# Moving the routing stages of a PEER expert layer to earlier chunks, and one wait of the value loads

**Trace summary.** The page is one execution under the profiler, slowest core; times in us unless marked ns, Lnnn a source line. Parts: engine busy times, 40 slices in busy tenths (PEclk is TensorE's granted clock), DMA queues, the critical chain, the costliest instruction groups (busy, mean ns, idle before and its releaser), DMA issues. The chain is left out here.

```text
span 3643.8 us, 52499 instructions
## 1 busy us (share of the span) xinstructions
PE 3473.3 (95%) x17778; PEld 3032.8 (83%) x17778; DVE 2596.9 (71%) x5086; ACT 1415.9 (39%) x2400; POOL 1650.4 (45%) x1144
## 2 busy tenths in 40 slices
PE   7988998999999999999988989899999999999999
PEld 5566887999999988888874768789999999888887
DVE  7855341588999668888788553406899995788886
ACT  4245333434343433333332544334344444333332
POOL 3731524486767632222156325144767675322221
PEclk8989999999999999999989899999999999999999
DMA  4103313598999999999630033136889999999996
GB/s 148 32 24 108 101 47 103 197 317 286 351 309 334 306 382 377 353 350 356 242 112 22 24 119 108 46 104 207 306 304 346 323 318 319 390 364 352 356 350 231
DMA packets 337918, 858.46 MB, mean 236 GB/s; under 512 B 36896, under 2 KB 157088, under 8 KB 334240
## 3 DMA queue, kind: packets, MB, share of 16 engines
q1 hardware_dynamic: 227104, 536.89, 43.9%
q0 software_dynamic: 73728, 268.47, 19.3%
q10 hardware_dynamic: 36864, 50.35, 3.7%
HBM read 743.37 MB, written 112.20 MB: 235 GB/s over the span
## 5 line engine op out<-in xcount | busy, mean ns | idle before, releaser
L1885 POOL DMA_INDIRECT t_stages<-in_peer_v,t_idx x256 | 258.3, 1009 | 726.4 <-DVE pair L2096 710.8
L1872 POOL TENSOR_TENSOR t_ul<-t_u,t_uh 128x1024 fp32r<-128x1024 f32 x168 | 403.1, 2399 | 206.7 <-ACT t_uh L1789 206.2
L2131 PE MATMUL pair<-h_high,t_uh 128*128 128x384 f32 x1376 | 472.9, 344 | 12.2 <-PEq L119 12.2
L2166 PE MATMUL pair<-h_high,t_ah 128*128 128x512 f32 x1536 | 474.5, 390 | 4.9 <-DVE h_high L2085 4.9
L2166 PE MATMUL pair<-t_v_early,t_ah 128*128 128x512 f32 x1536 | 473.3, 389 | 0.4 <-DVE t_v_early L2085 0.4
L2131 PE MATMUL pair<-h_low,t_uh 128*128 128x384 f32 x1376 | 462.0, 336 | 0.0
L2131 PE MATMUL pair<-h_high,t_ul 128*128 128x384 f32 x1376 | 461.6, 336 | 0.0
L297 POOL TENSOR_TENSOR x_w_low<-x_w_raw,x_w_high 128x512 fp32r<-128x512 f32 x128 | 175.7, 1381 | 438.9 <-ACT x_w_high L290 233.7
L2166 PEld LDWEIGHTS pair<-h_high,t_ah 128*128 128x128 f32 x1536 | 288.7, 188 | 66.5 <-issue 6.9
L2166 PEld LDWEIGHTS pair<-t_v_early,t_ah 128*128 128x128 f32 x1536 | 287.9, 188 | 61.8 <-issue 2.3
L1799 ACT ACTIVATE t_act<-pair 128x384 f32<-128x384 f32 x256 | 125.8, 491 | 532.1 <-PE pair L2131 529.1
(11 more groups left out here) (436 smaller groups left out, 8122.9 us busy)
## 6 DMA issues: line engine op xcount, KB each, us to landing
t_u<-in_peer_u SPq DMA_DIRECT2D x256, 512.0 KB, 5.2
t_stages<-in_peer_v SPq DMA_DIRECT2D x256, 512.0 KB, 5.5
acts<-t_act ACTq DMA_DIRECT2D x256, 192.0 KB
gates<-t_stages SPq DMA_DIRECT2D x96, 512.0 KB, 7.7
t_stages<-acts SPq DMA_DIRECT2D x256, 192.0 KB, 5.6
t_stages<-gates SPq DMA_DIRECT2D x32, 768.0 KB, 8.1
t_u<-gates SPq DMA_DIRECT2D x32, 768.0 KB, 7.9
p_w_raw<-in_peer_wq SPq DMA_DIRECT2D x64, 256.0 KB, 3.0
```

Source lines behind the costliest of these rows:

```text
L1872: e.tensor_tensor(ul[n % U_SLOTS], u[:, n % U_SLOTS, :, :], uh[n % U_SLOTS].bitcast(F32), ALU.subtract).then_inc(u_split, 1)
L1885: e.indirect_dma_start(value_slot[j % V_SLOTS], None, v_rows, bass.IndirectOffsetOnAxis(ap=idx[:, j:j + 1], axis=0)).then_inc(value_got[j ...
L2131: mm = e.matmul(out, a[n % U_SLOTS][:, q, :], b[:, 1:TT, q, :], start=(q == 0 and m == 0), stop=(q == KT - 1 and m == 2))
L2166: mm = e.matmul(k.bank[2 * t + half][:, :], l[:, s, (t - 1) * P:t * P], r[s][:, half * 512:(half + 1) * 512], start=(begins and m == 0), s ...
```

**Timings so far.**

- time, median of 3 runs: 3643.78 us (3642.1 to 3645.53)
- profiled execution: time, span: 3645.53 us, 3643.8 us
- mean granted TensorE clock: 0.977
- TensorE busy: 3473.3 us (95%)
- VectorE busy: 2596.9 us (71%)
- ScalarE busy: 1415.9 us (39%)
- GpSimd busy: 1650.4 us (45%)
- chain that ended last: TensorE 30% of the span, L2131 15%, L2166 14%

**Computes.**

```python
def peer_ffn(h, w_query, sub_keys, u_tab, v_tab):
    q = (h @ w_query).reshape(B, L, PEER_HEADS, 2, PEER_HALF)
    s = jnp.einsum('blhtd,htnd->blhtn', q, sub_keys)
    s1, i1 = lax.top_k(s[:, :, :, 0], PEER_TOPK)
    s2, i2 = lax.top_k(s[:, :, :, 1], PEER_TOPK)
    cand_s = s1[..., :, None] + s2[..., None, :]        # 16 x 16 pairs
    cand_i = i1[..., :, None] * PEER_NKEYS + i2[..., None, :]
    top_s, pos = lax.top_k(cand_s, PEER_TOPK)
    idx = jnp.take_along_axis(cand_i, pos, axis=-1)
    gate = jax.nn.softmax(top_s, axis=-1)
    ...
    u = u_tab[i_blk]
    a = jax.nn.gelu(jnp.einsum('tkd,td->tk', u, h_blk))
    return jnp.einsum('tk,tkd->td', g_blk * a, v_tab[i_blk])
```

**Modification.** It moves START, the chunk in which each tile's spreading begins, from 33, 67, 101 to 30, 63, 96. The schedule by which gathers are placed begins at 12 instead of 15, and the first six gathers all stand behind split 15 instead of behind splits 14 to 16. The stores of the gates are tied to START and move with it; the last half of tile 3 is stored at one piece a chunk (chunks 117 to 124) instead of four pieces in three chunks (122 to 127). The loads of value chunks 4 to 7, each of which waited for one act store, stand behind the wait for all act stores and all gate stores.

```diff
-    START = {1: 33, 2: 67, 3: 101}
+    START = {1: 30, 2: 63, 3: 96}
...
         def dot_times():
-            times, at = [], 15.0
+            times, at = [], 12.0
...
         def gather_after(j):
-            return 14 + j // 2 if j < R_SLOTS else math.ceil(times[j - R_SLOTS] + 1) + 2
+            return 15 if j < R_SLOTS else math.ceil(times[j - R_SLOTS] + 1) + 2
         def store_after(t, half, piece):
             if half == 0:
                 return START[t] + 13 + piece
-            return START[t] + 21 + (2 * piece if t < TT - 1 else piece * 3 // 4)
+            return START[t] + 21 + (2 * piece if t < TT - 1 else piece)
...
                 load_gates(0, 1)
-                for n in range(RING, BODY):
-                    e.wait_ge(a_stored[n % A_SLOTS], 16 * (n // A_SLOTS + 1))
-                    chunk(0, n, False)
                 for slot in range(A_SLOTS):
                     e.wait_ge(a_stored[slot], 16 * (NKEY // A_SLOTS))
                 e.wait_ge(stored[1], 16 * (PIECES - 1) * (TT - 1))
+                for n in range(RING, BODY):
+                    chunk(0, n, False)
                 with e.Fori(0, TURNS - 1) as turn:
```

**Predicted.** VectorE's routing was taken to set the pace of the expert-score loop, where TensorE hardly waits otherwise. Over two layers, 34 us lost there, less 6 for gathers and 3 for the value loop, gave +25 us: 3668 us, 3652 to 3682.

**After the run.** New time over old: 1.0169, so slower.

The changed kernel takes 3701.57 us (median; 3696.98 to 3708.14) against 3642.94 us before: a ratio of 1.0169, 95% interval 1.0141 to 1.0197, some 59 us slower. The forecast was 3668 us, with a range of 3652 to 3682.

The account below looks back on a forecast made before the run.

Parts of the forecast that it names:

- the term of the u loop: Expert-score loop: waits for t_sel and five more chunks (20.8 us) behind tile 3's, +17 us per layer, +34 in two.
- TensorE waits for t_sel where it was asked for sooner: Transposes in the expert-score loop: waits of about 8.8 us for tile 1, about 4.2 us more each for tiles 2 and 3.
- a sooner t_sel: Last routing result in the expert-score loop: t_sel of tile 3 comes about 4 us earlier than 1150.
- Gathers set earlier give 3 us per layer back: VectorE's three routes: earlier gathers shorten waits for rows (5.2 us in tile 1's), net -3 us per layer.
- The value loop gains 1 to 2 us per layer: Value loop's start, where TensorE waited 2.5 us: stores that end sooner may gain 1 to 2 us per layer.
- the late loads have room: Value loads 4 to 7, held until all acts are stored, have some 10 us of room before chunk 4.
- chance of 0.85 for slower: Whole kernel: slower 0.85, within 0.2% 0.08, faster 0.07.
- Slack in the chain (3.7 us here): Tile 1 before the change: t_sel ready at 804.9 us, TensorE came at 808.6, so 3.7 us spare.

**Why the prediction had the direction right and the size wrong.**

The main cause of the 59 us is the earlier START. Moving START alone, with nothing else of the change, made the kernel 1.18% slower (1.01% to 1.35%), some 43 us: VectorE's routing result came no sooner, so TensorE waited for it three times a layer, ran at half its clock after each wait, and had five more chunks to do behind the last one. Of the rest, the place of the value loads is worth some 8 us: with loads 4 to 7 back in their place the two value loops were 3.0 and 5.3 us shorter. That kernel was some 13 us faster in all, with overlapping intervals, and 4.4 us of its profile lay in the first u loop, ahead of these loads. The step of the forecast that failed is the term of the u loop, put at +17 us per layer and measured at 27.0.

**TensorE waits for t_sel where it was asked for sooner: right.** The forecast took three waits per layer, of 8.8, 4.2 and 4.2 us. The waits for t_sel were 4.9, 4.1 and 4.2 us, and waits of 4.8 us for late splits stood ahead of the first. With 34 chunks kept between tiles and all three moved by three chunks, two of the three waits vanished and the kernel took 3678.34 us, 1.08% above the kernel before.

**The size of the u loop's term: wrong, +17 us per layer against 27.0 measured (26.0 and 25.5 with START alone).** The term was five chunks behind the last wait, 20.8 us, less about 4 us for a sooner t_sel. The five chunks were right. Two things were not.

1. The idle time was priced as idle time only. The changed kernel's TensorE, idle for 4.8 us, then showed a granted clock of 0.53 over the next 6.2 us, where before it was 1.00: 1.2 GHz instead of 2.4. With idle matmuls put into the same waits, the clock stayed at 1.00 and the stretch from the first t_sel to the loop's end shrank from 514.3 and 514.7 us to 508.1 and 507.6, though TensorE did more. That is 6 to 7 us per layer, for three waits, which the forecast put at nothing. The Trainium skill, page "TensorE: Matmul & The Clock Gate", section "Loop structure matters more than you think", says that whether matmuls stay warm is determined by the loop nest, and shows a wait between matmuls after which they run cold. This trace agrees: the transposes behind the waits took 417 to 421 ns instead of 272 to 273.

2. The forecast let tile 3's t_sel come about 4 us sooner, since VectorE, which had stood 4.4 us for the transposes of tile 1, would no longer have to. That such a gain carries through to the next tile is right: in the first layer of the kernel with the value loads back in their place, tile 1's transposes came 132.8 us after the loop's start and tile 2's 303.4, both 2.5 us sooner than before (135.3 and 305.9). But the gain needs t_sel of tile 1 where it was, at 131.5 us from the loop's start. In the changed kernel it came at 135.1, and the transposes at 135.2, as late as before; nothing was gained.

The sum of the measured loop: each period behind a wait got longer by the slow clock, so that tile 3's transposes came at 480.5 us instead of 476.4. From there to the loop's end it was 146.0 us before and 168.9 after: five chunks at 4.16 us are 20.8, and 2.1 more is slow clock. So 4.1 + 2.1 = 6.2 us of slow clock and 20.8 us for the chunks are the 27.0 us that the loop lost.

**Gathers set earlier give 3 us per layer back: wrong.** VectorE's waits for rows while it routed tile 1 went from 5.2 us in three times to 6.2 in one. That is only 1.0 us of the 3.6 by which t_sel of tile 1 came later. The stretch from the end of tile 0's route to t_sel of tile 1, in the kernel before and in the changed one (length, then VectorE's busy time and its instructions):

```profile
730.76:804.90 74.14, 68.54 (x257) 1.00 0.97 327
726.46:804.30 77.84, 71.22 (x257) 0.97 0.92 318
```

The same 257 instructions were busy 2.7 us longer. With START alone and the old gather schedule they were busy 74.8 us, with 2.4 us of waits for rows, and t_sel came at 135.0 us in the first layer and 132.2 in the second. So the later t_sel is not shown to come from the gathers; the last section has the rows of one instruction that took longer. What the gathers did do shows at the splits. All six first gathers, and a seventh that had to wait for a dot, stood ahead of one split in GpSimd's program, so that splits were late at chunks 16 to 20. With START put back and all else as changed, which was some 22 us slower than before, the late split of chunk 16 alone took 5.3 us of the first layer (9.44 us from one chunk's gelu to the next one's instead of 4.16). In the change they were nearly free, because the wait for t_sel that follows was there anyway: with START alone that wait was 11.8 us and with the change 4.9, and the u loops differ by 1.0 and 1.5 us. Costs ahead of the same wait do not add up.

**The value loop gains 1 to 2 us per layer, the late loads have room: half right.** With START alone the value loop took 523.7 and 522.6 us instead of 525.9 and 527.0, a gain of 2.2 and 4.4 us, more than forecast; that the sooner end of the stores made it fits, but no run sets the stores apart. But the room of 10 us for loads 4 to 7 was counted to TensorE's chunk 4. The first to be held up is VectorE, which multiplies chunk 4 by its gates ahead of finishing chunk 3. With the loads in their old place the value loop took 3.0 and 5.3 us less and the kernel 3686.55 us, 1.34% above the kernel before instead of 1.69%; with the loads late but VectorE's gating of chunk 4 moved behind chunk 3's low parts, it took 1.7 and 3.1 us less, and TensorE waited on chunk 4 for 3.6 us in the first layer. So the wait is made partly by VectorE's order, and for the rest by the load itself.

The forecast's chance of 0.85 for slower was well placed; the range, whose upper end was 3682, was not. Left open: what the gathers and the last stores are worth by themselves in the change, and by how much t_sel of tile 1 varies from one execution to another. The kernel with START, gathers and stores changed (1.0134) and that with START alone (1.0118) lie within each other's intervals.

**What to carry to other kernels.**

When a step is moved earlier in a loop, look at who makes what it waits for, and what that maker's own chain of steps takes; the time is that chain and the work that stands behind the last wait. Slack in the chain (3.7 us here) is a gain only if the step ahead of it ends no later than before. Price an idle gap of TensorE twice where the rows show a full clock before it: the gap, and the work behind it at the lower clock (here 4 to 5 us idle cost 2.1 to 2.4 us more). For a load that leaves later, its room ends at the first engine whose program order has it ahead of other work, and not where its data is finally used.

**What was not expected of the hardware.**

After a wait of 2.64 us at chunk 16 the matmuls first went on at their old pace (a matmul every 0.17 us), and 1.2 us later fell to one every 0.32 us; the granted clock was 1.00 from 740.68 to 741.84 and 0.50 from there to 745.00. The rows, of TensorE's timeline in the changed kernel:

```profile
740.68 0.44 PE L2130 MATMUL pair<-h_high,t_uh 128*128 128x384 f32 x1 [2.64 <-POOL t_ul L1871]
740.96 0.33 PE L2130 MATMUL pair<-h_low,t_uh 128*128 128x384 f32 x1
...
742.13 0.52 PE L2130 MATMUL pair<-h_low,t_uh 128*128 128x384 f32 x1
742.45 0.52 PE L2130 MATMUL pair<-h_high,t_ul 128*128 128x384 f32 x1
```

So the lower clock can come after the work has been taken up again. A wait of 0.21 us (in the kernel with the value loads back, ahead of the transposes of tile 1) left the clock at 1.00 and the transposes at 273 ns.

The second is a VectorE instruction on 128x128 values that took 2.65 us in the changed kernel and 0.23 us before. GpSimd's timeline shows a split of u under way, and the instruction ended 0.1 us behind it. First the changed kernel, then the same instruction before:

```profile
780.41 2.65 DVE L2010 TENSOR_SCALAR t_off<-t_rowf 128x128 f32<-128x128 f32 x1
...
780.57 2.40 POOL L1871 TENSOR_TENSOR h_low<-t_u,h_high 128x1024 fp32r<-128x1024 f32 x1
...
780.55 0.23 DVE L2011 TENSOR_SCALAR t_off<-t_rowf 128x128 f32<-128x128 f32 x1
```

With START alone another one, at 779.76, took 2.50 us and ended 0.1 us behind the split of 779.77. These rows suggest that VectorE's route gets longer or shorter by where its small instructions fall among GpSimd's splits; no run sets this apart.
